# Mask loads moved to the weight queue, and the work between two attention heads put in another order

**Profile.** The page is one execution under the profiler, slowest core; times in us unless marked ns, Lnnn a source line. Parts: engine busy times, 40 slices in busy tenths (PEclk is TensorE's granted clock), DMA queues, the critical chain, the costliest instruction groups (busy, mean ns, idle before and its releaser), DMA issues.

```text
span 1714.4 us, 23907 instructions; the slowest of 8 cores (1692.2 to 1714.4 us)
## 1 busy us (share of the span) xinstructions
PE 1665.1 (97%) x8648; PEld 795.8 (46%) x8648; DVE 627.5 (37%) x1186; ACT 395.3 (23%) x684; POOL 115.0 (7%) x221
## 2 busy tenths in 40 slices
PE   6999999999999989999999999999999999999997
PEld 2444555555555444444444444444444444444443
DVE  1772121211112345555455534431131221311586
ACT  2200100001001545565455522401101111011000
POOL 3100000000000000000000010011010010100000
PEclk9999999999999999999999999999999999999999
DMA  9987155444463965577645462446556464441831
GB/s 137 175 167 139 58 99 99 89 90 89 89 118 66 212 99 134 126 152 161 147 106 119 98 110 44 80 69 110 92 90 115 80 123 80 72 83 37 260 145 74
DMA packets 80721, 190.07 MB, mean 111 GB/s; under 512 B 12704, under 2 KB 42016, under 8 KB 74720
## 3 DMA queue, kind: packets, MB, share of 16 engines
q0 software_dynamic: 31248, 110.18, 39.3%
q1 hardware_dynamic: 49360, 78.36, 15.5%
HBM read 273.09 MB, written 25.59 MB: 174 GB/s over the span
## 4 chain that ended last, share of the span: by engine, by line
PE 90%; DMA 6%; DVE 2%; issue 1%; POOL 0%; DVEq 0%; ACT 0%; SPq 0%; ACTq 0%; POOLq 0%
PE ps L564 34%; PE ps L604 10%; PE ps L762 10%; PE ps L619 10%; PE ps L772 6%; PE ps L659 3%; PE ps L644 3%; PE ps L548 3%; PE ps L540 3%; DMA R_P<-sel_scr 2%; PE ps L612 2%; PE ps L530 2%; PE ps L522 2%; DMA R_P<-rec_scr 1%; PE ps L680 1%; DMA rec_scr<-rq 1%
## 5 line engine op out<-in xcount | busy, mean ns | idle before, releaser
L564 PE MATMUL ps<-R_XT,R_P 128*128 128x512 bf16 x3072 | 707.2, 381 | 3.0 <-DVE R_P L1108 3.0
L564 PEld LDWEIGHTS ps<-R_XT,R_P 128*128 128x128 bf16 x3072 | 298.9, 98 | 347.5 <-issue 9.3
L879 ACT ACTIVATE R_P<-ps 128x512 bf16<-128x512 f32 (+2 forms) x320 | 163.1, 556 | 58.9 <-PE ps L644 53.7
L762 PE MATMUL ps<-R_Y,R_P 128*128 128x512 bf16 x768 | 168.4, 379 | 0.0
L619 PE MATMUL ps<-R_MG,R_P 128*128 128x512 bf16 x768 | 168.1, 379 | 0.0
L604 PE MATMUL ps<-R_P,R_Y 128*128 128x384 bf16 x1024 | 167.7, 326 | 0.0
L914 ACT ACTIVATE R_P<-ps 128x512 f32<-128x512 f32 x96 | 57.3, 597 | 418.4 <-PE ps L564 418.4
L1145 DVE TENSOR_TENSOR R_P<-R_P 128x512 bf16<-128x512 bf16 (+2 forms) x336 | 117.4, 371 | 62.1 <-ACT R_P L879 44.5
L1244 DVE TENSOR_TENSOR rden<-ps,R_P 128x512 f32<-128x512 f32 x32 | 22.1, 692 | 320.4 <-PE ps L762 320.1
L604 PEld LDWEIGHTS ps<-R_P,R_Y 128*128 128x128 bf16 x1024 | 100.2, 98 | 67.1
L659 PE MATMUL ps<-R_P,R_MG 128*128 128x512 bf16 (+3 forms) x432 | 116.4, 313 | 11.6 <-DVE R_P L1145 8.1
(11 more groups left out here) (122 smaller groups left out, 1092.2 us busy)
## 6 DMA issues: line engine op xcount, KB each, us to landing
R_P<-wA POOLq DMA_DIRECT2D x96, 512.0 KB, 6.1
R_P<-xc POOLq DMA_DIRECT2D x8, 1536.0 KB, 14.4
R_P<-wbr POOLq DMA_DIRECT2D x48, 256.0 KB, 4.9
R_MG<-kT_scr SPq DMA_DIRECT2D x8, 1024.0 KB, 14.3
R_MG<-v_scr SPq DMA_DIRECT2D x8, 1024.0 KB, 16.3
kT_scr<-R_P SPq DMA_DIRECT2D x8, 768.0 KB, 3.8
v_scr<-R_P SPq DMA_DIRECT2D x16, 384.0 KB, 3.1
R_Y<-wA POOLq DMA_DIRECT2D x8, 512.0 KB, 17.7
```

Source lines behind the costliest of these rows:

```text
L564: i = h.matmul(PS[bank_of[name]][:, :], lhsT=ws[sl][:, kc, :], rhs=xT[:, kc, half * 512:(half + 1) * 512], start=kc == 0, stop=kc == 15)
L762: i = h.matmul(PS[b][:, :], lhsT=wbr_sb[fc % 2][br][:, kc, :], rhs=Y[:, br * 8 + kc, half * 512:(half + 1) * 512], start=kc == 0, stop=kc ...
L879: h.activation(out=pT[k % 8][:, 0:w], in_=PS[banks.of("s", hd, ui)][:, 0:w], func=AF.Exp, scale=SCALE_A).then_inc(act_exp.handle, act_exp. ...
```

**Old kernel.**

- time of the profiled execution: 1715.98 us
- span of its slowest core (core 3): 1714.4 us
- spans of the eight cores: 1692.2 to 1714.4 us
- TensorE busy: 1665.1 us (97%)
- VectorE, ScalarE, GpSimd busy: 627.5, 395.3, 115.0 us
- GpSimd's queue (software): 110.18 MB, 39.3% of the 16 DMA engines' span
- SyncE's queue (hardware): 78.36 MB, 15.5%

**Reference program.**

```python
def _moba_attention(q, k, v):            # 8 heads of 128, keys in 16 blocks of 256
    k_mean = k_blocks.mean(axis=3)
    s_blk = einsum('bhqd,bhnd->bhqn', qc, k_mean)          # one score per query and block
    s_blk = where(blk_ids < blk, s_blk, -inf)
    _, sel = lax.top_k(s_blk, 3)                           # three best past blocks
    ... softmax over the keys of the three blocks and of the own block (causal), times v

proj = x @ w_in                          # 2048 inputs; q, k, v, z, u, v_g, z_g, q_c, z_c, gates
y_a = _moba_attention(q_a, k_a, v_a) * silu(z_a)
y_g = gelu(u) * (tril(w_s) @ layer_norm(gelu(v_g)) + b_s) * silu(z_g)
y_c = softmax(q_c @ mem_k) @ mem_v * silu(z_c)             # 256 memory tokens
merged = gates[0]*(y_a @ w_branch_attn) + gates[1]*(y_g @ w_branch_sgu) + gates[2]*(y_c @ w_branch_mem)
x = layer_norm(DN_ALPHA * x + merged @ w_out)
```

**Modification.** The eight mask loads of a head leave SyncE's order and are issued by GpSimd, behind the head's z weights and ahead of the next head's q weights. u and z change places, on TensorE, on ScalarE and in the weight order. Block scores of the next head are made at unit 27 instead of after the last unit, and VectorE makes the choice in three parts after units 30, 33 and 36. The choice is turned before u, mix, u and z. The keys and values of the next head are loaded in the middle of the head before. VectorE finishes the second half of a head after unit 10 of the next one, and the first half before it inverts the sums of the second.

```diff
 # weight order: ("q", h), ("zg", h), then
-("z", h), ("u", h)
+("u", h), ("z", h)
 # GpSimd
             stream(("q", 0), ("mk", 7), ("mv", 7), ("z", 0), ("zg", 0), ("u", 0))
+            e.wait_ge(pe_kv, "v", 7, 2, 0)
+            for g in range(3):
+                load_mask(0, g)
+            e.wait_ge(pe_kv, "v", 7, 2, 1)
+            for g in range(3, 8):
+                load_mask(0, g)
             for hd in range(1, 8):
-                stream(("q", hd), ("zg", hd), ("z", hd), ("u", hd))
+                stream(("q", hd), ("zg", hd), ("u", hd), ("z", hd))
+                for g in range(8):
+                    load_mask(hd, g)
 # load_mask, unchanged, now GpSimd's
             def load_mask(hd, g):
                 if hd >= 1:
                     e.wait_ge(dve_msk, hd - 1, ...)      # last use of this mask
                 e.wait_ge(st_sel, hd)                    # the choice has been stored
                 src = sel_d[hd].rearrange("(n t) q -> n (t q)", t=8)[2 * g:2 * g + 2, 128 * g:1024].partition_broadcast(128)
                 h.dma_start(out=dst, in_=src)
 # SyncE
             for hd in range(8):
                 turn_sums(hd, 0)
+                if nxt < 8:
+                    if hd >= 1:
+                        e.wait_ge(pe_att, "pv", hd - 1, NU // 4 - 1)
+                    load_kt(nxt)
+                    load_vh(nxt)
                 hand_round(hd, 0)
                 turn_sums(hd, 1)
                 if nxt < 8:
                     store_sel(h, e, nxt)
                 hand_round(hd, 1)
-                if hd + 1 < 8:
-                    for g in range(8):
-                        load_mask(hd + 1, g)
-                e.wait_ge(pe_att, "pv", hd, NU // 4 - 1)
-                if hd + 2 < 8:
-                    load_kt(hd + 2)
-                    load_vh(hd + 2)
 # TensorE
                 for ui in range(NU):
                     score(hd, ui)
                     if ui < 4:
                         proj((3,), *early, 0, range(4 * ui, 4 * ui + 4))      # q of the next head
                     elif 6 <= ui < 22:
                         proj((3,), *early, 1, range(ui - 6, ui - 5))
+                    elif ui == 27 and nxt < 8:
+                        block_scores((3,), nxt)
                     if ui >= LAG:
                         pv(hd, ui - LAG)
                 for n in range(LAG):
                     proj(SCORES, *late, 0, range(4 * n, 4 * n + 4))           # zg
                     pv(hd, NU - LAG + n)
-                if nxt < 8:
-                    block_scores(SCORES, nxt)
                 proj(SCORES, *late, 1)
                 if nxt < 8:
+                    transpose_sel(SCORES, nxt)
+                    proj(SCORES, "u", nxt, 0)
+                    mix(SCORES, nxt)
+                    proj(SCORES, "u", nxt, 1)
                     proj(SCORES, "z", nxt, 0)
-                    transpose_sel(SCORES, nxt)
                     proj(SCORES, "z", nxt, 1)
-                    proj(SCORES, "u", nxt, 0)
-                    proj(SCORES, "u", nxt, 1)
-                    mix(SCORES, nxt)
 # VectorE
+                    if ui == 10 and hd >= 1:
+                        finish(hd - 1, 1)
-                    if ui == NU - 6:
+                    if ui == 34:
                         invert_sums(hd, 0)
+                    if nxt < 8:                # select(nxt) cut in three
+                        if ui == 30:
+                            past_scores(nxt)
+                        elif ui == 33:
+                            three_best(nxt)
+                        elif ui == 36:
+                            seen_blocks(nxt)
                 take_sums(hd, 1)
                 if nxt < 8:
-                    select(nxt)
                     turned_sel(nxt)
+                finish(hd, 0)
                 invert_sums(hd, 1)
-                finish(hd, 0)
-                finish(hd, 1)
                 if nxt < 8:
                     mixed(nxt)
+                else:
+                    finish(hd, 1)
```

**Outcome.** Slower: a run takes 2.8% more time than it did.

The changed kernel takes 1770.91 us (median of 4, 1756.66 to 1785.76) against 1718.11 us before: slower, ratio 1.0279 with a 95% interval of 1.0215 to 1.0344. The profiled execution is the shortest of the four, 1756.66 us, so what follows accounts for 40.7 us (spans of 1755.1 and 1714.4 us) of a median difference of 52.8 us. Of the four executions, 1785.76 us counts as a slow one and is left out of the ratio, as slow ones are in the ratios of the experiments.

The account below looks back on a forecast made before the run. The prediction took TensorE to set the end. Its terms, 31 us for late q plus 4 us for the choice less 27 us of gain, summed to +8 us: 1725 us, range 1700 to 1750 us.

Parts of the forecast that it names:

- right sign: Whole kernel: slower by 8 us, chance 0.60, against 0.32 for faster and 0.08 for the same.
- q would come late: At each change of heads, q weights queued behind eight masks land near 790.5 us, wanted at 786.6 us: 4 us late.
- the rate for masks and q: DMA at the change of heads: 2.36 and 0.52 MB at an estimated 219 GB/s, 13 us, and some 2 us to land.
- Forecast wait: TensorE at the first unit of seven heads: q 4 us late; 4.5 us each with lost clock, 31 us in all.
- The clock term: TensorE: clock lost in q's pause, 0.5 us a head, against perhaps 4 us of reduced clock given back.
- The price of the choice among the short units: Units 30 to 36: some 3 us of VectorE work a four-unit lead may not hide, another 4 us or so in all.
- The gain: Change of heads: TensorE's 23 us of waits for VectorE and perhaps 4 us of reduced clock given back, 27 us.
- The strongest other outcome named: SyncE's queue: masks need less than their 11.98 us of issue, q late a microsecond at most, about 1698 us; faster had 0.32.

**Why the prediction had the right sign and too small a size.**

The main cause of the loss is the place of the q weights in GpSimd's queue. TensorE needs them at the first unit of a head, and they can be issued only after eight mask loads, which themselves wait for the choice of blocks to be stored. TensorE waits 51.6 us for them on the slowest core, and 32.4 to 46.4 us on the others. With q issued ahead of the masks and nothing else altered, the kernel takes 1694.0 us instead of 1770.9 us, against 1718.1 us before the change.

- **That q would come late, and when it is wanted, was right.** The forecast had the masks start 3.5 us after the choice is turned, and q wanted 14.6 us after that turn; the trace of the third head has 3.2 us and 14.7 us (677.3 to 692.0 us).
- **The step that failed is the rate for masks and q.** The forecast took 219 GB/s from a whole 52 us stretch (138 GB/s at a DMA share of 0.63) and so moved 2.88 MB in 13 us, plus 2 us to land. From the first mask's issue to q's arrival it took 21.9 us in the third head (680.55 to 702.45 us), 15.4 us in the seventh and 14.7 us in the eighth, 18.6 us in the mean of seven heads. The forecast thus fits only the quickest heads. The slow part is the masks: in the third head the last of them landed about 19 us after the first was issued, and q, 0.52 MB, some 3 us later; among the stretches of 3 us were some at 137 and 36 GB/s. The broadcast of the reciprocals, 0.26 MB in the same time, was left out as well. Forecast wait: 4 us a head, 28 us; measured 51.6 us, of it 50.0 us at seven heads with single waits from 2.65 to 10.6 us.
- The Trainium skill, page "DMA: Bandwidth & Descriptors", section "Anatomy of one DMA — SWDGE (gpsimd) path", gives about 2.0 us fixed plus bytes at 436 GB/s for one DMA from this queue. By an estimate from that page of the Trainium skill, with its fixed time counted once, masks and q would need 8.6 us and q would not be late at all. This trace does not agree: 14.7 to 21.9 us.
- The Trainium skill, page "DMA: Bandwidth & Descriptors", section "Two DMAs through the same engine are not ordered", says that descriptors of one queue on one engine start in order but are pipelined. The trace agrees with the start in order as far as it goes: q, issued behind the masks, landed about 3 us after the last of them, 16.4 us after its own issue, where such a load's median is 6.3 us.
- **The clock term was too small.** After each of the five waits of over 5 us the first four matmuls took 1.86 us instead of 1.03 us, the time at a granted clock of one half (1.2 of 2.4 GHz). Matmul time grew by 7.6 us net. The forecast had 0.5 us a head, 3.5 us, and 4 us given back, so next to nothing net.
- **The price of the choice among the short units was wrong.** The forecast had another 4 us. VectorE's masking line held TensorE up for 1.9 us in nine waits of at most 0.3 us, where it had been 8.1 us before. Here, cut in three parts, the 3 us of choice are nearly hidden by the four-unit lead.
- **The gain was about right and showed only once q was out of the way.** The forecast gave back 27 us. The waits of before fell from 23.4 us to 5.1 us, and with q ahead of the masks the kernel is 24 us faster than before. VectorE's waits for the reciprocals fell from 68.6 us to 10.0 us. The forecast put those waits down to SyncE's queue; in the kernel before, the load was issued at 780.14 us and took 9.1 us to land beside the masks. It is no quicker in the changed kernel (8.4 us in the third head): VectorE now needs them only later, in the next head.
- **The strongest other outcome named, about 1698 us if q were not late, is what the kernel does with q ahead of the masks: 1694.0 us.** Its reason was wrong: the masks were not quick enough.
- **What the terms leave.** In the profiled execution they come to 40.9 us instead of the 8 us forecast. The other 12 us of the 52.8 us lie between it, the shortest of four, and the median, and no profile shows them.

The loss does not come from GpSimd as the place of the masks, only from q behind them. With all moves kept but the masks on SyncE, after the reciprocals, the kernel took 1702.9 us, 9 us more than with the masks on GpSimd behind q: VectorE then waited 20.3 us for masks, and TensorE 11.5 us for VectorE's masking. And moving the masks alone, without the new order of the rest, costs most: 1825.5 us, with 128.8 us of waits for q. The head then begins sooner after its masks (8.65 us after the first one at the third head, instead of 11.46 us), and 2 MB of keys and values are loaded beside them: at the last change of heads, where there are none, q landed in 9.3 to 9.8 us on the eight cores, and in 14.0 to 17.8 us at the one before.

What stays open: why the same transfer takes 21.9 us at one head and 15.4 us at another, and why the kernel's times spread over 29 us. The traces point to the eight cores' masks meeting each other. At the second head they all issue them within 5.3 us, and q lands 12.5 to 16.3 us after its issue; at the eighth they are spread over 22.7 us, and q lands in 8.8 to 10.2 us. No run separated the cores, so this is argued, not shown. Nor is it known why the DMA engines of one core stood empty for 1 us with q still awaited. The profile covers only the shortest execution; that the longer ones wait still longer for q is argued, not shown.

**What to carry to other kernels.**

A queue with one order passes a wait on to everything behind it. Before putting a load that waits for fresh data into a prefetch queue, look at what comes next in it and when that is needed, and issue the prefetch first if its buffer is already free; here that is 77 us. When estimating a burst, do not scale a rate from a long stretch: take the landing times of bursts in the trace, expect them to differ (here the longest, 21.9 us, was half as long again as the shortest, 14.7 us), and count what other queues send in that moment.

**What the runs showed of the hardware.**

- The 16 DMA engines moved between 36 and 232 GB/s in neighbouring stretches of 3 us, with the share at 0.61 or above in all of them; two with a share of 1.01 and 1.49 moved 215 and 137 GB/s. Here a share near 1 said that the engines were occupied, not how fast they moved data.
- GpSimd issued eight broadcast mask loads in 5.5 us, 0.69 us each. SyncE took 12.42 us for the same eight. The first landed 7.4 us after its issue from SyncE and 6.2 us from GpSimd. Whether the slower issue or the later start (7.3 instead of 2.6 us after the choice's store) cost the 9 us, no run separates.
- Loads of 1 MB of keys took 14.3 us to land (median) while masks and weights moved beside them, and 5.2 us in mid-head.
- The granted clock was at half after each wait of 5.18 us or more in the changed kernel; after 3.43 us it fell just after work had begun again, and after 2.65 us the following matmuls kept their 1.03 us.
